# Hybrid decoder step on 8 cores: gate/up weights issued among the down columns, cached V stored by position and loaded ahead of z1, cached-row copies moved

## What was changed

- A new input `cvt` holds cached V by position (128, 16, 128); `vc_b` is loaded from it whole, with a semaphore of its own, which is waited for ahead of the cached values only. z1 is issued after K and V, and its wait (`pe.xs`, 11) moves with it.
- The two copies of cached rows to the outputs (HBM to HBM) are issued after the first four sample states.
- For every group but the first, the gate weights of its first block are issued ahead of the down load of column 3 of the group before, the up weights ahead of that of column 5. The wait for the up weights moves behind the first gate sum.

```diff
--- before.py
+++ after.py
@@ -147,6 +147,7 @@
     ck = din("ck", [NSB, 128, 128])
     cv = din("cv", [NSB, 128, 128])
     ckt = din("ckt", [128, NSB, 128])
+    cvt = din("cvt", [128, NSB, 128])
     cmk = din("cmk", [NSB, 128, 1024])
     cmv = din("cmv", [NSB, 256, 512])
     consts = din("consts", [128, NCONST])
@@ -827,7 +828,7 @@

     def pe_swa_scores():
         pe.wait_ge(*at('dve.sw', 'qTs'))
-        pe.wait_ge(*at('kct', 'all'))
+        pe.wait_ge(*at('kct'))
         for g in range(2):
             b = pe_bank(RL, ('ss', g), ('act.sw', 'Pc', g))
             for s in range(NSB):
@@ -848,6 +849,7 @@
             pe.matmul(bank(b)[0:64], lhsT=vs_al[:, g, :], rhs=pn, start=True, stop=True).then_inc(*sig('pe.sw', 'on', g))
             b = pe_bank(RL, ('dn', g), ('act.sw', 'dn', g))
             pe.matmul(bank(b)[0:64], lhsT=onesb[0:TS, 0:64], rhs=pn, start=True, stop=True).then_inc(*sig('pe.sw', 'dn', g))
+        pe.wait_ge(*at('vct'))
         for g in range(2):
             b = pe_bank(RL, ('dc', g), ('dve.sw', 'dc', g))
             pe.matmul(bank(b)[0:64], lhsT=onesb[:, 0:64], rhs=Pc[:, g].rearrange("p b a l -> p (b a l)"), start=True,
@@ -996,7 +998,6 @@
         for fb, nf in enumerate(FB):
             for blk in range(nf // 2):
                 pe.wait_ge(*at('wg%d' % (n % 2), n))
-                pe.wait_ge(*at('wu%d' % (n % 2), n))
                 for c2 in range(2):
                     for gi, (g0, gsz) in enumerate(GROUPS):
                         if n == 0 and c2 == 0:
@@ -1006,6 +1007,8 @@
                         b = pe_bank(ALL, ('fg', n, c2, gi), ('act.sg', n, c2, gi))
                         pe_acc(bank(b)[:, 0:gsz], ks(wg[n % 2][:, :, c2 * 128:(c2 + 1) * 128]),
                                ks(h3T[:, :, g0:g0 + gsz])).then_inc(*sig('pe.ffn', 'fg', n, c2, gi))
+                        if c2 == 0 and gi == 0:
+                            pe.wait_ge(*at('wu%d' % (n % 2), n))
                         b = pe_bank(ALL, ('fu', n, c2, gi), ('dve.aT', n, c2, gi))
                         pe_acc(bank(b)[:, 0:gsz], ks(wu[n % 2][:, :, c2 * 128:(c2 + 1) * 128]),
                                ks(h3T[:, :, g0:g0 + gsz])).then_inc(*sig('pe.ffn', 'fu', n, c2, gi))
@@ -2119,8 +2122,6 @@
             if m == 16:
                 pool.wait_ge(*at('pe.xs', 7))
                 load_w('z0')
-        pool.wait_ge(*at('pe.xs', 11))
-        load_w('z1')

     def pool_hm(s):
         h = h0f[s % NH]
@@ -2136,7 +2137,9 @@
         pool.wait_ge(*at('pe.kvp', 'kv', 8))
         pool.wait_ge(*at('pe.xtrs', 9))
         pool.dma_start(out=kcT, in_=ckt).then_inc(*sig('kct', by=16))
-        pool.dma_start(out=vc_b, in_=cv.rearrange("b j c -> j b c")).then_inc(*sig('kct', 'all', by=16))
+        pool.dma_start(out=vc_b, in_=cvt).then_inc(*sig('vct', by=16))
+        pool.wait_ge(*at('pe.xs', 11))
+        load_w('z1')
         pool.wait_ge(*at('pe.sw', 'ats', 1))
         pool.wait_ge(*at('pe.qtr', 7, 1))
         pool_rcs(0)
@@ -2165,11 +2168,14 @@
         pool.dma_start(out=mkb[s % 4], in_=cmk[s].rearrange("d (h m) -> d h m", h=4)).then_inc(*sig('mk%d' % (s % 4), s, by=16))
         pool.dma_start(out=mvb[s % 4], in_=cmv[s].rearrange("(mt m) c -> m mt c", m=128)).then_inc(*sig('mv%d' % (s % 4), s, by=16))

+    def load_gate_up(n, up):
+        dst, src, nm = (wu, w_up, 'wu') if up else (wg, w_gate, 'wg')
+        for k0 in range(0, NK, 4):
+            pool.dma_start(out=dst[n % 2][:, k0:k0 + 4], in_=src[n, :, k0:k0 + 4]).then_inc(*sig('%s%d' % (nm, n % 2), n, by=16))
+
     def load_gu(n):
-        for k0 in range(0, NK, 4):
-            pool.dma_start(out=wg[n % 2][:, k0:k0 + 4], in_=w_gate[n, :, k0:k0 + 4]).then_inc(*sig('wg%d' % (n % 2), n, by=16))
-        for k0 in range(0, NK, 4):
-            pool.dma_start(out=wu[n % 2][:, k0:k0 + 4], in_=w_up[n, :, k0:k0 + 4]).then_inc(*sig('wu%d' % (n % 2), n, by=16))
+        load_gate_up(n, False)
+        load_gate_up(n, True)

     def pool_program():
         pool_front()
@@ -2215,12 +2221,15 @@
         f0 = 0
         for nf in FB:
             for blk in range(nf // 2):
-                if n >= 2:
-                    pool.wait_ge(*at('pe.ffn', 'fu', n - 2, 1, 2))
-                if n >= 1:
+                if n >= 1 and (blk or f0 == 0):
+                    if n >= 2:
+                        pool.wait_ge(*at('pe.ffn', 'fu', n - 2, 1, 2))
                     load_gu(n)
                 n += 1
             for cb in range(8 if f0 < 36 else 2):
+                if cb in (3, 5) and f0 < 36:
+                    pool.wait_ge(*at('pe.ffn', 'fu', n - 2, 1, 2))
+                    load_gate_up(n, cb == 5)
                 if m >= 2:
                     pool.wait_ge(*at('pe.fd', m - 2, 8))
                 d0 = f0 * D + cb * nf * 256
@@ -2264,11 +2273,11 @@
         for l in range(4):
             sp.dma_start(out=s_k[:, 124 + l, :], in_=kvo[l:TS:4, 2, :]).then_inc(*sig('kvout', by=16))
             sp.dma_start(out=s_v[:, 124 + l, :], in_=kvo[l:TS:4, 3, :]).then_inc(*sig('kvout', *(('all',) if l == 3 else ()), by=16))
-        sp.dma_start(out=s_k[:, 0:124, :], in_=ck[:, 4:128, :]).then_inc(*sig('kvold', by=16))
-        sp.dma_start(out=s_v[:, 0:124, :], in_=cv[:, 4:128, :]).then_inc(*sig('kvold', by=16))
         sp.wait_ge(*at('pe.q', 0, 7))
         for s in range(NH):
             sp.dma_start(out=h0f[s], in_=sssm[s]).then_inc(*sig('h0f%d' % s, s, by=16))
+        sp.dma_start(out=s_k[:, 0:124, :], in_=ck[:, 4:128, :]).then_inc(*sig('kvold', by=16))
+        sp.dma_start(out=s_v[:, 0:124, :], in_=cv[:, 4:128, :]).then_inc(*sig('kvold', by=16))
         for s in range(NSB):
             sp.wait_ge(*at('dve.sm', 'hn', s, 1))
             sp.dma_start(out=s_ssm[s], in_=h0f[s % NH]).then_inc(*sig('hs%d' % (s % NH), s, by=16))
@@ -2398,6 +2407,7 @@
         m['ck'] = f(np.asarray(inp['cache_swa_k'])[0, sb].reshape(NSB, 128, 128))
         m['ckt'] = f(m['ck'].transpose(2, 0, 1))
         m['cv'] = f(np.asarray(inp['cache_swa_v'])[0, sb].reshape(NSB, 128, 128))
+        m['cvt'] = f(m['cv'].transpose(1, 0, 2))
         m['cmk'] = f(np.asarray(inp['cache_mem_k'])[0, sb].reshape(NSB, 256, 4, 128).transpose(0, 3, 2, 1).reshape(NSB, 128, 1024))
         m['cmv'] = f(np.asarray(inp['cache_mem_v'])[0, sb].reshape(NSB, 256, 512))
         m['pc'] = make_pc(c)
```

## What the kernel has to compute

```python
proj = h @ lp['w_in']
z, xbc, dt_raw, q, k, v = jnp.split(proj, [s1, s2, s3, s4, s5], axis=-1)
...
kcat = jnp.concatenate([kbuf.astype(k.dtype), k], axis=1)
vcat = jnp.concatenate([vbuf.astype(v.dtype), v], axis=1)
att = swa_cached(q, kcat, vcat, pos, k_pos, sinks)
k_new, v_new = kcat[:, -nbuf:], vcat[:, -nbuf:]
...
def ffn(h, lp):
    return (jax.nn.silu(h @ lp['w_gate']) * (h @ lp['w_up'])) @ lp['w_down']
```

## Where the time went without the edit

| | us |
|---|---|
| two timed runs | 2036.13 and 2207.76 (median 2121.95) |
| profiled execution, its own time | 2033.46 |
| span of its slowest core (core 0) | 2032.2 |
| spans of the eight cores | 2004.6 to 2032.2 |
| granted TensorE clock, mean by core | 0.941 to 0.952 |
| TensorE busy | 1785.1 (88%) |
| VectorE / ScalarE / GpSimd busy | 788.2 / 592.6 / 368.0 |
| DMA queue of GpSimd | 111.24 MB, 34.2% of the engines' span |

### Profiler output for the unedited kernel

One profiled execution on the slowest core, in us unless ns is written; L12 is line 12 of the kernel. 1 busy time (PEld: TensorE's weight loads), 2 busy tenths in 40 slices (PEclk: granted clock), 3 DMA queues, 4 the chain that ended last, 5 costly groups with the idle time before them and its releaser, 6 DMA issues.

```text
span 2032.2 us, 34114 instructions; the slowest of 8 cores (2004.6 to 2032.2 us)
## 1 busy us (share of the span) xinstructions
PE 1785.1 (88%) x12868; PEld 1005.6 (49%) x12868; DVE 788.2 (39%) x1467; ACT 592.6 (29%) x888; POOL 368.0 (18%) x554
## 2 busy tenths in 40 slices
PE   2887897978788699887699998999999999999997
PEld 1444553433333344543344595447844854584464
DVE  2676764547767422427511131112311421141127
ACT  5697452254655302625710000000000000000104
POOL 0200111054655300022102011110201112020100
PEclk9998899888788699898899999999999999999998
DMA  8731257011211677378425136431733265055334
GB/s 218 138 123 38 43 84 113 1 72 44 84 63 53 133 163 155 89 113 136 63 42 84 26 67 96 84 68 28 121 57 63 42 105 91 14 81 104 66 84 176
DMA packets 72414, 173.95 MB, mean 86 GB/s; under 512 B 10528, under 2 KB 19488, under 8 KB 68640
## 3 DMA queue, kind: packets, MB, share of 16 engines
q0 software_dynamic: 55616, 111.24, 34.2%
q1 hardware_dynamic: 15776, 60.40, 9.2%
q10 hardware_dynamic: 864, 0.15, 0.0%
HBM read 263.58 MB, written 21.42 MB: 140 GB/s over the span
## 4 chain that ended last, share of the span: by engine, by line
PE 66%; DVE 9%; ACT 8%; DMA 8%; issue 8%; POOL 1%; DVEq 0%; ACTq 0%; SPq 0%; POOLq 0%
PE ps L481 56%; DMA wu<-w_up 3%; ACT xn L1073 2%; PE ps L628 2%; DVE state L1472 2%; DMA xine<-xpv 2%; PE ps L640 2%; DMA vc_b<-cv 2%; DVE cacc L1542 1%; PE ps L655 1%; PE ps L700 1%; PE ps L701 1%; DVE rden L1893 1%; DVE h0f L1472 1%; ACT L1076 1%
## 5 line engine op out<-in xcount | busy, mean ns | idle before, releaser
L481 PE MATMUL ps<-mixT,wg 128*128 128x512 bf16 (+1 forms) x2112 | 351.8, 320 | 17.0 <-DMA wu<-w_up 15.6
L481 PE MATMUL ps<-mixT,wu 128*128 128x512 bf16 (+1 forms) x2112 | 346.0, 317 | 0.0
L1435 ACT ACTIVATE sg<-ps 128x512 f32<-128x512 f32 x132 | 62.5, 473 | 877.0 <-PE ps L481 877.0
L1472 DVE TENSOR_TENSOR aT<-sg,ps 128x512 bf16<-128x512 f32 x132 | 70.1, 532 | 587.5 <-PE ps L481 587.5
L481 PE MATMUL ps<-wd,aT 128*128 128x256 bf16 x2432 | 271.0, 273 | 4.6 <-DVE aT L1472 3.6
L481 PEld LDWEIGHTS ps<-mixT,wg 128*128 128x128 bf16 x2112 | 162.5, 99 | 188.3 <-issue 25.6
L481 PEld LDWEIGHTS ps<-wd,aT 128*128 128x128 bf16 x2432 | 235.6, 98 | 32.1 <-issue 5.4
L481 PEld LDWEIGHTS ps<-mixT,wu 128*128 128x128 bf16 x2112 | 161.3, 98 | 166.1
L1472 DVE TENSOR_TENSOR resid<-resid,ps 128x256 f32<-128x256 f32 (+1 forms) x344 | 156.9, 463 | 174.3 <-PE ps L481 171.7
L481 PE MATMUL ps<-wblk,mixT 128*128 128x512 bf16 (+1 forms) x576 | 129.1, 385 | 1.2 <-ACT mixT L1273 1.2
L2170 POOL DMA_DIRECT2D wg<-w_gate x88 | 47.1, 557 | 407.6 <-PE ps L481 354.3
(11 more groups left out here) (303 smaller groups left out, 2080.4 us busy)
## 6 DMA issues: line engine op xcount, KB each, us to landing
wg<-w_gate POOLq DMA_DIRECT2D x88, 256.0 KB, 7.7
wu<-w_up POOLq DMA_DIRECT2D x88, 256.0 KB, 11.2
wd<-w_down POOLq DMA_DIRECT2D x50, 320.0 KB, 6.0
xin<-xo SPq DMA_DIRECT2D x8, 1024.0 KB, 6.1
h0f<-sssm SPq DMA_DIRECT2D x16, 512.0 KB, 4.9
s_ssm<-h0f SPq DMA_DIRECT2D x16, 512.0 KB, 3.3
wblk<-w_out POOLq DMA_DIRECT2D x16, 512.0 KB, 14.7
xin<-xo SPq DMA_DIRECT2D x32, 256.0 KB, 8.2
```

Source lines behind the costliest of these rows:

```text
L481: i = pe.matmul(out, lhsT=lhs[k], rhs=rhs[k], start=(k == 0), stop=(k == n - 1))
L1435: act.activation(out=sg[k % 2][:, 0:gsz], in_=bank(B.of[('fg', n, c2, gi)])[:, 0:gsz], func=AF.Silu).then_inc(*sig('act.sg', n, c2, gi))
L1472: dve.tensor_tensor(out=out, in0=in0, in1=in1, op=op).then_inc(*sig(*(mark or ('dve.step',))))
```

## Expected

TensorE was taken to set the pace, its matmuls broken by waits for transfers. From 2033.5 us, 13.6 (K and V) plus 15.6 (FFN) less 4 (down loads) is 25 us off: 2010 us, range 1992 to 2034.

## On the chip

The edit saved 1.5% of the run time.

| | before | after |
|---|---|---|
| timed, median, us | 2122.39 (8 runs, 2034.92 to 2260.2) | 2007.0 (9 runs, 2003.48 to 2011.56) |
| ratio after / before, 95% interval | | 0.9851 (0.9835 to 0.9868) |
| profiled execution, us | 2033.46 | 2006.23 |
| spans of the eight cores | 2004.6 to 2032.2 | 1994.1 to 2005.0 |
| slowest core | 0 | 5 |

Half of the runs of before were disturbed ones above 2,100 us, so its median says little; the ratio compares undisturbed runs, and is about 30 us of some 2,037. That is 1.5%, well clear of the noise and short of 2%.

A forecast was written before the change was run, and what follows sets the result against it.

The forecast's parts named there:

- a sum of 25 us: Whole kernel: 13.6 us for cached K and V plus 15.6 us for FFN group changes, less 4 us.
- the two places: Cached K and V ahead of z1, and the group changes in the FFN, where TensorE waits for transfers.
- the FFN term: FFN group changes: all 15.6 us of TensorE waits go, less 4 us allowed for delayed down loads.
- The term of the same kind: Sixteen matmuls after the V stall take 6.13 us, the next sixteen 3.45; the slow stretch should go: 2.7 us.
- all 15.6 us of core 0 would go: FFN group changes: weights issued at columns 3 and 5 have several columns more, removing four waits of 15.6 us.
- The stall went as forecast: Cached V: landing before the scores, it should end TensorE's 10.9 us wait.
- The cause of V's late landing: Cached V: on the chain 32.7 us from issue to landing, because queued behind z1.
- half a microsecond at eight places: FFN down loads: 1 MB put ahead of each at columns 3 and 5 costs 0.5 us each, 4 us.
- The rival of 9 us at each place: FFN: eight inserted loads each delay a down column about 9 us, 72 added against 29 saved; slower by over 2%: 0.03.

## Afterwards

### Why the total came near, and which steps of the prediction were wrong

The forecast was 2010 us, from a sum of 25 us off 2,033.5; measured were 2007.0 us and a ratio of 0.9851, about 30 us. The direction and the two places were right. With the FFN part alone the kernel took 0.9900 of the time, with the part on K, V, z1 and the copies alone 0.9947, and the product is the whole change's ratio within its interval: two stalls of TensorE for transfers were removed, and little took their place.

**The step that failed** is the FFN term: 15.6 us of stall less 4 us for the down loads, 11.6 us. The FFN part alone gave about 20 us. What was put at nothing is the slow clock behind the stalls: 5.8 us on core 0. On that core the stall of 15.6 us and these 5.8, less 0.9 us of new waits for down weights, make 20.5 of the 20.8 us by which its FFN stretch got shorter. The term of the same kind that the prediction did count, 2.7 us behind the wait for V, was not there.

**Main cause, FFN (about two thirds).** Before, TensorE stood at the four group changes for the up weights of the next block, 6.3 to 17.1 us in all by core, and came out of the longer stalls at the lower clock. The prediction said that all 15.6 us of core 0 would go: they did. It left out what the same profile showed behind them: after stalls of 5.2, 4.6 and 3.8 us sixteen gate matmuls took 6.39, 5.25 and 5.00 us instead of 3.6, and the group of gate matmuls 351.8 us against 346.0 after the change. So on core 0 the stretch from first to last down column fell by 20.8 us (811.1 to 790.3), not by 15.6 less 4. The Trainium skill says in TensorE: Matmul & The Clock Gate, section "What's actually happening", that the array's clock is gated by how busy it has been recently; the trace agrees with 0.50 granted from 1239.6 to 1243.0 us, behind the 5.2 us stall.

The prediction gave all of this to the issue of the loads at columns 3 and 5, and did not weigh the other piece, where TensorE waits. With the wait for the up weights alone moved behind the first gate sum, all loads as before, the kernel measured 0.9926 (0.9896 to 0.9956) against 0.9900 (0.9877 to 0.9924) for the whole FFN part: 3.6 us of gate work cover most of each stall. So one line is enough for most of the gain. That does not make the earlier issue idle: in the changed kernel the up weights land 25 to 34 us ahead of the first gate sum of their group, so that there the place of the wait no longer matters. From this, the earlier issue alone should remove the stall as well, at the price of the new waits for down weights; it was not run.

**K and V (about one third).** The stall went as forecast: 10.9 us of waiting for V on core 0 are gone, and from the fourth q unit to the first z matmul core 0 takes 73.4 us (322.29 to 395.7) instead of 83.9 (329.83 to 413.7), 10.5 us less. Two sub-steps failed.

- The term of 2.7 us for the slow q unit after the stall brought nothing. On core 0 the units behind the scores and behind the values took 6.20 and 5.27 us before, and take 5.31 and 6.33 us after: 11.5 against 11.6; the mean over the eight cores is 10.8 against 11.0. They are slow with no wait for V at all. The first z unit even takes 5.19 us on core 0 instead of 3.64; it is slow on five cores after the change and on two before. What TensorE does ahead of the two q units, with and without the stall, is short matmuls of 32 columns with gaps for the softmax between them; that these set the clock was read from the timeline and not tested by itself.
- The cause of V's late landing was put at its place behind z1. With only the two HBM to HBM copies of cached rows moved, V stayed behind z1 and in rows of 512 bytes and landed after 14.5 to 20.5 us instead of 25.1 to 32.7, and no core waited. With the copies left in place, but V by position, K and V ahead of z1 and a semaphore for V alone, V landed after 16.4 to 22.1 us and no core waited either. Either was enough; the prediction's reading named only the place in the queue. The Trainium skill states in DMA: Bandwidth & Descriptors, "Queues, rings and completion order", that each DMA engine takes turns between the queue rows that have work; the trace agrees in that K, V, z1 and the copies, from two queues, all finish late together (14.3 to 32.7 us on core 0), and K, V and z1 earlier without the copies (11.1 to 17.7).

**The new wait at the down columns.** Said was 4 us, half a microsecond at eight places. Measured: 0.9 to 6.3 us by core, 3.0 on average, 6.3 on the slowest, in up to five stalls of at most 2.2 us; the longer ones are at down loads that were issued behind 1 MB of gate or up weights. Size and place were right. The rival of 9 us at each place and 2076 us did not come about.

**One core for eight.** The sum was made on core 0. In the profiled executions that core lost 38.1 us (2032.2 to 1994.1), core 5 only 5.1 (2010.1 to 2005.0); the time is that of the slowest, which was another core afterwards, and it lost 27.2. Of the 38.1 us, 7.5 were won ahead of the fourth q unit, where the change does not act yet; the cores differ by about as much there in either kernel (K is issued at 315.4 to 322.3 us before, at 315.5 to 323.3 after). Before, the `wu` wait was 13.0 to 17.1 us on cores 0, 3, 4, 7 and 6.3 to 8.4 on the others. The errors (2.7 us too much, 5.8 us too little, one core's terms for a maximum over eight) partly cancelled: that the total came so close was partly luck.

### What to carry to other kernels

Before moving a load, ask whether the wait for it can be moved: two operands that are loaded one after the other need two waits, each at its first use, and the work on the first covers part or all of the transfer of the second. When a load lands late, list all transfers in flight in that stretch, outputs that nobody waits for included, before blaming its place in its own queue. Price a stall with the matmuls behind it, but compare those with the same matmuls where there is no stall, and do the sum for the fastest and the slowest core.

### What the runs showed of the hardware that was not expected

- The wait for the up weights (`wu`) splits the cores in pairs (0,1), (2,3), (4,5), (6,7): in each pair one core had it about twice as long. It was the core that came later to its first down column, each counted from its own first instruction: before, cores 0, 3, 4, 7 (1159.8, 1152.2, 1160.7, 1157.4 us against 1156.1, 1145.0, 1151.2, 1152.6); with only K, V, z1 and the copies changed it was cores 1, 2, 5, 6, now the later ones, with 16.3 to 19.5 us against 7.2 to 9.4. All eight kernels profiled here show the later core of each pair with the longer FFN stretch, in the changed kernel too, where the wait is for down weights (6.3 against 3.4 us on cores 5 and 4, 5.0 against 1.2 on 6 and 7). The Trainium skill has in HBM Reference, "Specifications (TRN2)", that the two cores of a pair share its HBM bandwidth; that fits the pattern, but whether this is the cause, and why the later core pays, was not tested.
- Two HBM to HBM copies of 992 KB, issued by another engine on another queue, kept the DMA engines busy, with short gaps, until about 354 us instead of 336 (slices of 2 us, core 0) and nearly doubled V's landing time (32.7 against 17.7 us).
- The length of a stall alone did not tell whether the clock fell. On core 0 before, the FFN's stall of 2.0 us was followed by sixteen matmuls at full speed (3.61 us), those of 3.8, 4.6 and 5.2 us by 5.00, 5.25 and 6.39 us. Over all kernels and cores profiled, no stall at a group change shorter than 2.0 us was followed by a slow sum and all from 3.7 to 6.0 us were; in between it went either way (on core 5 before, sixteen matmuls took 5.06 us after a stall of 2.5 us; on core 6 they took 3.61 us after one of 3.3 us).
